# A hybrid SSD, attention and expert layer: input loads, weight splits, bias split and one store put in other places

## The edit

Six things are put in other places or on other engines. The four tiles of x are loaded ahead of all weights, and the first two weight chunks are split behind the copies of h. Weight chunk 8 is split ahead of the first attention unit. The two subtractions of the bias split run on GpSimd, and the first bf16 cast stands ahead of the first mixed tile on ScalarE. The last normed tile is stored by SP's queue, between the fourth and fifth load of the first expert's up weights, and no longer by ScalarE's. The count of tokens per expert goes to another PSUM bank (3 in place of 2), and is signalled and copied together with the last tile's places.

```diff
--- before.py
+++ after.py
@@ -474,11 +474,8 @@
 
         @block.sync
         def _(sp):
-            def load_x(j):
+            for j in range(NT):
                 sp.dma_start(xres[:, j, :], x_v[:, j, :]).then_inc(x_loaded[j], 16)
-
-            load_x(0)
-            load_x(1)
 
             def load_params():
                 with nc.allow_non_contiguous_dma(reason="small parameters by partition"):
@@ -495,9 +492,6 @@
                         sp.dma_start(dst, src.to_broadcast([P, src.shape[1]])).then_inc(late_params_loaded, 16)
 
             for m in range(IN_CHUNKS):
-                if m == len(V_CHUNKS):
-                    load_x(2)
-                    load_x(3)
                 if m == IN_RING:
                     load_params()
                 if m >= IN_RING:
@@ -566,7 +560,10 @@
             store_hn(2)
 
             sp.wait_ge(mixed, 2 * NT)
-            for k in (0, 1, 2, 4, 5, 6):
+            for k in (0, 1, 2, 4):
+                load_up(0, k)
+            store_hn(NT - 1)
+            for k in (5, 6):
                 load_up(0, k)
             sp.wait_ge(norm_turned, 2 * NT + 1)
             for j in (2, 3):
@@ -678,6 +675,12 @@
             assert n == N_CONSTS
 
 
+
+            for q in range(1, PIECES):
+                rows = slice(0, PIECES * E) if q == 1 else slice(q * E, PIECES * E)
+                pool.wait_ge(bias_piece, 1 if q == 1 else PIECES)
+                nc.gpsimd.tensor_tensor(bias_rows[rows, :], bias_rows[rows, :], bias_tab[rows, :], ALU.subtract).then_inc(bias_rest, 1)
+
             def limit(name, value):
                 reg = pool.alloc_register(name)
                 pool.reg_mov(reg, value)
@@ -791,11 +794,9 @@
                 act.wait_ge(x_loaded[j], 16)
                 square_of_tile(j, j)
                 root_of_tile(j)
-                if j == 1:
-                    split_in(0)
-                    copy_h(0)
-                    split_in(1)
-                    copy_h(1)
+                if 1 <= j < 3:
+                    copy_h(j - 1)
+                    split_in(j - 1)
             copy_h(2)
             copy_group(G_V)
             copy_h(3)
@@ -818,7 +819,7 @@
                 elif g == G_QK + 6:
                     act.wait_ge(lam_dots, 1)
                     nc.scalar.activation(lam_s[:, 2:4], lam_s[:, 0:2], ACT.Exp).then_inc(lam_exps, 1)
-                if g % 2 and g < G_XBC - 1:
+                if g % 2:
                     split_in(5 + (g - G_QK) // 2)
             act.wait_ge(cum_args, 1)
             nc.scalar.activation(dts[:, 8:11, :], dts[:, 8:11, :], ACT.Exp).then_inc(cum_exp, 1)
@@ -853,8 +854,6 @@
                 if u + 1 < UNITS:
                     exp_unit(u + 1)
                 copy_w(u)
-                if u == 0:
-                    split_in(8)
                 if u % AH == 2 and u > AH:
                     square_o(u // AH - 1)
                 elif u % AH == 3 and u < UNITS - 1:
@@ -940,13 +939,13 @@
                                          ACT.Copy).then_inc(half_copied, 1)
 
             copy_y(2)
+
+            act.wait_ge(bias_rows_loaded, 16 * 2 * PIECES)
+            act.wait_ge(ssd_turned, NT)
+            nc.scalar.activation(bias_tab, bias_rows[0:PIECES * E, :], ACT.Copy).then_inc(bias_piece, 1)
             copy_mixed(0)
             norm_y(3)
             norm_mixed(0)
-
-            act.wait_ge(bias_rows_loaded, 16 * 2 * PIECES)
-            act.wait_ge(ssd_turned, NT)
-            nc.scalar.activation(bias_tab, bias_rows[0:PIECES * E, :], ACT.Copy).then_inc(bias_piece, 1)
             copy_y(3)
             copy_mixed(1)
             norm_mixed(1)
@@ -961,9 +960,6 @@
             nc.scalar.activation(bias_tab[rows, :], bias_rows[rows, :], ACT.Copy).then_inc(bias_ready, 1)
             copy_mixed(3)
             norm_mixed(3)
-
-            act.wait_ge(normed, 2 * NT)
-            act.dma_start(hn_v[:, NT - 1, :], hrow[:, (NT - 1) % 2, :]).then_inc(hn_stored[(NT - 1) % 2], 16)
 
             turned = ps[:, 6:8, :].rearrange("p a n -> p (a n)")
 
@@ -1378,10 +1374,10 @@
                 last = mm(ps[:, 3, j * E:(j + 1) * E], strict[:], chosen[:, j, :], start=True, stop=(j == 0))
                 if j:
                     last = mm(ps[:, 3, j * E:(j + 1) * E], ones[:], earlier[:, j, :], start=False, stop=True)
+                if j == NT - 1:
+                    mm(ps[:, 3, NT * E:(NT + 1) * E], ones[:], earlier[:, j, :], start=True, stop=False)
+                    last = mm(ps[:, 3, NT * E:(NT + 1) * E], ones[:], chosen[:, j, :], start=False, stop=True)
                 last.then_inc(placed, 1)
-                if j == NT - 1:
-                    mm(ps[:, 2, NT * E:(NT + 1) * E], ones[:], earlier[:, j, :], start=True, stop=False)
-                    mm(ps[:, 2, NT * E:(NT + 1) * E], ones[:], chosen[:, j, :], start=False, stop=True).then_inc(placed, 1)
 
             turn_rows(1, 0)
             mix(2, 0)
@@ -1643,12 +1639,10 @@
             dve.wait_ge(gain_spread, 1)
             norm_rows(0)
             norm_rows(1)
-            split_in(0)
-            split_h(0)
-            split_in(1)
-            norm_rows(2)
-            split_h(1)
-            norm_rows(3)
+            for j in range(2):
+                split_h(j)
+                split_in(j)
+                norm_rows(j + 2)
             split_h(2)
             split_h(3)
             split_in(2)
@@ -1723,6 +1717,7 @@
             link(v.tensor_copy(dts[:, 8, :], ps[:, 7, 0:NHT]))
             link(v.tensor_copy(dts[:, 10, :], ps[:, 7, NHT:2 * NHT]))
             v.tensor_tensor(dts[:, 9, :], d[10], d[8], ALU.subtract).then_inc(cum_args, 1)
+            split_in(8)
 
             def conv(t):
                 dve.wait_ge(projected, G_XBC + t + 1)
@@ -1769,8 +1764,6 @@
                 if u % AH == 1 and u > AH:
                     keep_o(u // AH - 1)
                 weigh(u)
-                if u == 1:
-                    split_in(8)
                 if u % 2:
                     conv(u // 2)
                 if u % AH == 0 and u:
@@ -1926,6 +1919,8 @@
 
                 link(v.tensor_copy(val_tab[:, j, 0:1, 2], rankv[:, j, 0:1]))
                 dve.wait_ge(placed, j + 1)
+                if j == NT - 1:
+                    link(v.tensor_copy(counts, ps[:, 3, NT * E:(NT + 1) * E]))
                 link(v.scalar_tensor_tensor(prod, ps[:, 3, j * E:(j + 1) * E], 1.0, chosen[:, j, :], ALU.add, ALU.mult))
                 v.tensor_scalar(by_expert[:, j, 0:E], prod, -1.0, None, ALU.add).then_inc(pos_ready, 1)
                 dve.wait_ge(pos_ready, j + 1)
@@ -1942,16 +1937,11 @@
             choose(0)
             rms(NT + 1, D, NORM_EPS)
             norm_mixed(1)
-            dve.wait_ge(bias_piece, 1)
-            v.tensor_tensor(bias_rows[0:PIECES * E, :], bias_rows[0:PIECES * E, :], bias_tab, ALU.subtract).then_inc(bias_rest, 1)
             add_mixed(2, 1)
             choose(1)
             place_tokens(0)
             rms(NT + 2, D, NORM_EPS)
             norm_mixed(2)
-            rows = slice((PIECES - 1) * E, PIECES * E)
-            dve.wait_ge(bias_piece, PIECES)
-            v.tensor_tensor(bias_rows[rows, :], bias_rows[rows, :], bias_tab[rows, :], ALU.subtract).then_inc(bias_rest, 1)
             add_mixed(3, 0)
             dve.wait_ge(mix_turned, 2 * NT)
             link(v.memset(xg[:, KD * E:], 0.0))
@@ -2047,8 +2037,6 @@
                 link(v.tensor_tensor(gates[:], gates[:], small[:, 0:NT].unsqueeze(2).to_broadcast([P, NT, TOPK]), ALU.mult))
 
             def rank_experts():
-                dve.wait_ge(placed, NT + 1)
-                link(v.tensor_copy(counts, ps[:, 2, NT * E:(NT + 1) * E]))
 
                 link(v.scalar_tensor_tensor(key, counts, float(E), iota[:, 0:E], ALU.mult, ALU.subtract))
                 link(v.tensor_scalar(key[:, 0:1], key[:, 0:1], 1e6, None, ALU.add))
```

## The program it belongs to

```python
h = rms_norm(x, g_mix)
proj = h @ w_in                                   # z, xbc, dt, q, k, v
y_ssd = ssd_mixer(...)                            # causal conv, chunked scan, gated norm
y_att = diff_attn_mixer(...)                      # 4 heads, two softmaxes each, causal
x = x + concat([y_ssd, y_att]) @ w_out
x = x + moe_ffn(rms_norm(x, g_ffn), ...)          # 32 experts, top 4, w_up 1024x2048, w_down 1024x1024
gate = sigmoid(rms_norm(x, g_ple) @ w_ple_gate)
x = x + (p @ w_ple_proj) * gate
return rms_norm(x, g_final)
```

## The kernel as it stood

| what | value |
|---|---|
| time, 3 runs | median 1391.6 us (1390.71 to 1392.21) |
| the profiled execution | 1390.71 us, its span 1388.9 us |
| granted TensorE clock over the span | 0.981 |
| PE busy | 1307.1 us (94%) |
| DVE busy | 464.2 us (33%) |
| ACT busy | 270.3 us (19%) |
| POOL busy | 103.7 us (7%) |
| moved by DMA | 460.12 MB, 331 GB/s in the mean |

### Its profile

The page is one execution under the profiler, slowest core; times in us unless marked ns, Lnnn a source line. Parts: engine busy times, 40 slices in busy tenths (PEclk is TensorE's granted clock), DMA queues, the critical chain, the costliest instruction groups (busy, mean ns, idle before and its releaser), DMA issues.

```text
span 1388.9 us, 19439 instructions
## 1 busy us (share of the span) xinstructions
PE 1307.1 (94%) x7232; PEld 568.0 (41%) x7232; DVE 464.2 (33%) x1107; ACT 270.3 (19%) x435; POOL 103.7 (7%) x122
## 2 busy tenths in 40 slices
PE   7999999969999989999999999999999999999986
PEld 6776777743333323323223232233232232323365
DVE  5349875748611111202112111112121211112366
ACT  4334662511100100101000000001000100000435
POOL 1000000000110000000001100000000110000000
PEclk9999999959999999999999999999999999999988
DMA  7412024188999999999999999999999999999851
GB/s 207 140 61 92 31 64 141 46 318 333 417 416 418 417 416 416 415 405 417 418 417 418 417 417 417 416 416 417 417 417 417 417 418 416 416 416 397 322 214 61
DMA packets 106109, 460.12 MB, mean 331 GB/s; under 512 B 20194, under 2 KB 28922, under 8 KB 72819
## 3 DMA queue, kind: packets, MB, share of 16 engines
q1 hardware_dynamic: 99200, 442.23, 79.5%
q0 software_dynamic: 6720, 16.80, 3.1%
q10 hardware_dynamic: 146, 0.53, 0.1%
HBM read 449.41 MB, written 14.68 MB: 334 GB/s over the span
## 4 chain that ended last, share of the span: by engine, by line
PE 63%; DMA 26%; DVE 6%; ACT 4%; issue 2%; SPq 0%; DVEq 0%; POOLq 0%; ACTq 0%
PE ps L1441 45%; DMA ring<-in_w_up_dram 21%; PE ps L1152 8%; DMA ring<-in_w_down_dram 4%; PE ps L1419 2%; PE ps L1559 1%; PE ps L1329 1%; PE ps L1323 1%; DVE xres L2184 1%; DMA hn_rows<-work 1%; PE ps L1199 1%; DMA ring<-in_w_in_dram 1%; DMA zs<-hn_rows,gather_idx 1%; PE ps L1534 1%; PE ps L1119 0%
## 5 line engine op out<-in xcount | busy, mean ns | idle before, releaser
L1441 PE MATMUL ps<-ring,qkT 128*64 128x512 f32 (+1 forms) x2944 | 586.6, 600 | 31.2 <-DMA ring<-in_w_up_dram 30.5
L1441 PEld LDWEIGHTS ps<-ring,qkT 128*64 128x64 f32 (+1 forms) x2944 | 164.0, 129 | 413.4 <-issue 338.0
L1441 PE MATMUL ps<-ring,xbcT 128*64 128x512 f32 (+1 forms) x1856 | 296.1, 510 | 3.1 <-DMA ring<-in_w_down_dram 3.0
L2028 DVE TENSOR_SCALAR qkT<-ps 128x512 f32<-128x512 f32 (+2 forms) x32 | 26.4, 825 | 506.2 <-PE ps L1441 506.1
L1441 PEld LDWEIGHTS ps<-ring,xbcT 128*64 128x64 f32 (+1 forms) x1856 | 91.0, 125 | 185.8 <-issue 166.0
L706 POOL DMA_INDIRECT y_rows<-zs,scatter_idx x46 | 47.3, 1028 | 862.1 <-ACT zs L992 405.3
L978 ACT ACTIVATE qkT<-ps 128x512 f32<-128x512 f32 (+2 forms) x33 | 23.3, 707 | 350.1 <-PE ps L1419 350.1
L1983 DVE TENSOR_REDUCE slot_tok<-ps 128x1 f32<-128x2 f32 (+1 forms) x34 | 5.5, 161 | 232.3 <-PE ps L1413 232.3
L983 ACT ACTIVATE xbcT<-ps 128x512 f32<-128x512 f32 (+2 forms) x32 | 22.5, 704 | 300.8 <-PE ps L1419 300.8
L696 POOL DMA_INDIRECT zs<-hn_rows,gather_idx x48 | 51.1, 1064 | 340.7 <-issue 302.0
L992 ACT ACTIVATE zs<-ps 128x512 f32<-128x512 f32 (+2 forms) x32 | 22.5, 704 | 271.0 <-PE ps L1441 263.2
(11 more groups left out here) (362 smaller groups left out, 1220.2 us busy)
## 6 DMA issues: line engine op xcount, KB each, us to landing
ring<-in_w_up_dram SPq DMA_DIRECT2D x256, 1024.0 KB, 20.6
ring<-in_w_down_dram SPq DMA_DIRECT2D x128, 1024.0 KB, 24.6
ring<-in_w_in_dram SPq DMA_DIRECT2D x12, 1024.0 KB, 5.9
ring<-y_rows SPq DMA_DIRECT2D x3, 2048.0 KB, 9.5
ring<-in_w_out_dram SPq DMA_DIRECT2D x4, 1024.0 KB, 5.1
ring<-in_w_ple_gate_dram SPq DMA_DIRECT2D x4, 1024.0 KB, 9.8
xres<-in_x_dram SPq DMA_DIRECT2D x4, 512.0 KB, 7.4
ring<-y_rows SPq DMA_DIRECT2D x4, 512.0 KB, 5.6
```

Source lines behind the costliest of these rows:

```text
L1441: last = mm(ps[p * g.rows:(p + 1) * g.rows, bank, 0:n], stationary, moving[:, p * n:(p + 1) * n], start=start, stop=stop, skip_group_check ...
L2028: v.tensor_scalar(gate, ps[:, 0:banks, 0:BANK:2], SWIGLU_LIMIT, None, ALU.min).then_inc(gate_clamped, 1)
```

## On the chip

New time over old: 1.0072, so slower.

| kernel | median | runs | ratio to before, 95% interval |
|---|---|---|---|
| before | 1391.9 us | 1390.71 to 1392.77 | |
| changed | 1401.57 us | 1401.27 to 1402.87 | 1.0072 (1.0055 to 1.0087) |

The change made the kernel 9.7 us slower. The forecast was 1389.3 us, with a range up to 1393.0.

A forecast was written before the change was run, and what follows sets the result against it. Only the first 304 us change, with TensorE mostly busy; the expert stream behind, at 417 GB/s, carries gain or loss through whole. Start +2.4, attention -0.6, routing -4.1 make -2.3: 1389.3 us, range 1386.0 to 1393.0.

The forecast's parts named there:

- The step that failed: Routing: two bias subtractions of 3.3 us go from VectorE to idle GpSimd; last normed tile ready 2.7 us earlier.
- What VectorE shed: Routing: first subtraction's removal gains about 0.7 us, the second's, which delayed the third tile's choice, about 2.
- GpSimd needs 7 us or more and slows VectorE: Strongest way to slower: each subtraction this long, store waits as before, only the start's loss left, 1394 us; slower 0.16.
- The store: Routing, last normed tile: 8.84 us beside six queued expert loads should become about 7.5 behind four.
- the down loads would start 5 us earlier: Routing: bias table done before 278 us, so down loads start earlier, keeping the gather at 7.40 us or less.
- The start: Front: 1 MB more goes first, 2.5 us partly hidden; TensorE waits for second chunk's low half mid first group; +2.4 us.
- Chunk 8's early split: Attention: a 1.8 us TensorE wait goes, the 1.6 us wait before the first scores grows about 1.2; -0.6 us.

## Review

### Why the prediction was wrong

**The main cause is that GpSimd's subtraction blocks VectorE, and it was placed where VectorE carried the critical path.** The step that failed is the one that moved the two subtractions of the bias split to GpSimd, "which idles", and booked 2.7 us of gain up to the last normed tile with no price for what they do to VectorE. From the last sums of the scan to that tile the kernel took 48.04 us in place of 41.98, so 6.06 us more. While GpSimd runs its tensor_tensor of 3072 columns (6.05 us), an addition of VectorE with both inputs in SBUF, in the scan's last tile, took 5.75 us in place of 0.69. TensorE waited 4.7 us for what follows, and came back at the lower clock. With the subtractions back on VectorE, the rest of the change kept, the kernel took 1395.97 us in place of 1401.57: 5.6 of the 9.7 us. With the same subtraction cut into 24 instructions it took 1397.43 us, although GpSimd then worked 12.25 us in place of 6.05 on the first one.

Lengths within the profiled executions, in us, show the block and what it drew after it:

| kernel | scan's last sums to last normed tile | scan's last sums to end of the last bias cast | last normed tile to gather issued |
|---|---|---|---|
| before | 41.98 | 34.31 | 9.92 |
| changed | 48.04 | 38.17 | 13.32 |
| changed, subtractions back on VectorE | 41.20 | 33.53 | 15.61 |
| changed, subtractions in 24 pieces | 39.93 | 32.51 | 15.94 |
| changed, store back in ScalarE's queue | 47.17 | 37.74 | 10.64 |
| before, subtractions alone on GpSimd | 42.79 | 32.55 | 9.92 |

The bias table was late only where the block stood on the scan's last tile. GpSimd's greater length alone didn't make it late: with 12.25 us for the first subtraction it was finished 1.8 us sooner behind the scan's sums than before.

**The granted clock nearly doubled the damage.** The windows of the changed kernel show it (from:to, us, then busy us and instructions of TensorE's products, its weight loads, VectorE, ScalarE and GpSimd, then the clock, the DMA share and GB/s):

```profile
254.00:260.00 6.00, 1.27 (x5) 0.65 (x4) 5.29 (x14) 2.15 (x8) 0.00 (x0) 0.81 0.04 6
260.00:263.00 3.00, 3.00 (x15) 3.00 (x16) 1.45 (x2) 0.20 (x1) 0.00 (x0) 0.50 0.62 223
263.00:268.00 5.00, 5.00 (x19) 4.42 (x19) 2.55 (x11) 2.68 (x5) 0.00 (x0) 0.50 0.17 69
268.00:273.00 5.00, 5.00 (x18) 2.81 (x16) 1.45 (x3) 4.95 (x3) 0.00 (x0) 1.00 0.27 108
```

After the wait of 4.7 us TensorE stood at 1.2 GHz (0.50) from 260 to 268 us. Twelve products of the output projection took 3.94 us there, and 2.75 at full clock. Together with the turns and the router's products that is about 4.4 us on top of the 5.06 of the block. When the product behind it had ended, the delay had grown from 3.5 to 12.6 us.

**What VectorE shed was worth 1.3 to 3 us by the traces, against 2.7 forecast.** After the block, up to the last normed tile, the delay of the changed kernel fell from 12.6 to 9.6 us, so 3.0 came back. With the subtractions in pieces, where the block is nearly gone, the stretch to that tile was 2.05 us shorter than before; 0.78 of this is there too with the subtractions on VectorE, so the shedding itself gave 1.3 there. The block outweighed the gain.

**"GpSimd needs 7 us or more and slows VectorE" was named as the strongest way to slower, but mis-sized.** It was given 1394 us, as if it only took the gain away. That a 6 us instruction turns one 0.69 us addition into 5.75 and that the clock then halves was not in it. Nor was it in the prediction that ScalarE's cast, moved ahead, releases GpSimd at 247 us and not behind the first mixed tile's norm. With the subtractions alone on GpSimd in the kernel before, the cast left in its old place, VectorE was held for 5.79 and 4.30 us too, and the kernel took 1391.45 us against 1392.3, ratio 0.9995. That the cast's place makes this difference is read from the timelines; it was not run by itself.

**The store was mis-sized with the wrong sign.** The prediction let the last normed tile's store take 7.5 us behind four expert loads in SP's queue, less than the 8.84 it took beside six loads from ScalarE's. It took 12.24 us, and 14.53 and 14.87 in the two kernels in which the tile was ready sooner. With ScalarE's queue given back it took 9.56. In SP's queue it landed 22.1, 22.2 and 22.3 us after the end of the last bias cast (307.88 after 285.77, 300.97 after 278.77, 301.71 after 279.42), however early the tile was ready: that cast lets the expert loads start, and the store stood behind them. So in the changed kernel the block reached the gather through the late bias table as well. The Trainium skill, page "DMA: Bandwidth & Descriptors", section "Queues, rings and completion order", says that each DMA engine goes round between the queue rows it has work for, packet by packet; the 9.56 for 12.24 us agrees. In the time of the kernel the give-back showed as 1.2 us only, not clear of noise. Where the tile is ready early the store's queue should count for more: with the subtractions back on VectorE the gather was issued 15.61 us behind the tile, for 9.92 before. Both put back together was not run. That the down loads would start 5 us earlier missed too: the last cast of the bias ended at 285.8 us, 7.4 later than before, behind GpSimd's second subtraction (until 279.86) and the VectorE work that it held.

**The start cost what was forecast, but not in the way that was forecast.** The forecast was +2.4 us: part of the 2.5 us for the extra megabyte hidden, and a wait for the second weight chunk's low half inside the first group. The start alone changed gave 1394.05 us against 1391.84, so +2.2. But the first weight chunk came 2.85 us later (11.95 for 9.10) and its own low half was split 2.85 later, so nothing was hidden up to there. TensorE's wait of 4.2 us stood ahead of the group, for the first chunk, as the chain of waits of the changed kernel shows (start us, us, what):

```profile
2.85 9.10 DMA ring<-in_w_in_dram
...
13.91 2.30 DVE in_lo L1637
...
16.35 8.53 PE ps L1148 x24
```

Before, it had waited 2.1 us there, for the low half of h, which now was ready ahead of the chunk. The second chunk's low half was ready at 21.53 us, just as the group came to it at 21.61. The group started 1.8 us later and took 8.53 us in place of 7.36, with more of its products at the lower clock, so it ended 2.98 us later. That the sum came out near is luck in part.

**Chunk 8's early split was forecast at -0.6 us, and it gave nothing that can be told.** Alone it took 1391.43 us against 1391.84, ratio 0.9996 with 1 inside its interval. The wait of 1.8 us inside attention fell away and the one ahead of the scores grew by 1.0, to 2.6, close to the 1.2 forecast. Behind the wait of 2.6 us the granted clock of the changed kernel fell to 0.67 in the mean of 99 to 104 us, and the next twelve products took 4.43 us in place of 2.96:

```profile
99.00:104.00 5.00, 4.91 (x17) 3.55 (x17) 2.14 (x8) 0.84 (x5) 0.00 (x0) 0.67 0.53 200
```

This price is not fixed to the longer wait. Of the five kernels that wait 2.6 us there, four took 4.40 to 4.54 us for these products and one (subtractions back on VectorE) 2.96 at full clock; of the three that wait 1.6 us, two took 2.96 and 2.97 and one (before, with the subtractions alone on GpSimd) 4.41. So that the clock ate the gain is likely, but not shown.

**Open.** Of the delay of 11.76 us at the first expert 10.2 were left at the end. Where the expert stream gives 1.6 us back was not looked into; in the traces of the six other kernels the delay at the end was between 0.3 us more and 1.2 less than the delay at the first expert. The other bank for the counts was not run alone; in the trace it made VectorE wait 0.76 us at the last tile's places, while the store was still on its way, so it cost nothing there.

### What to carry to other kernels

Work given to an idle GpSimd isn't free for VectorE: find out which VectorE operations with two SBUF inputs, or casts from SBUF to SBUF, will stand beside it, and whether TensorE waits for one of them. If it must run there, cut it into short instructions, or let the event that releases it come at a place where VectorE has slack. A small store on which the next stage waits belongs in a queue that holds no large loads ahead of it: behind them its landing went by the loads, and a tile that was ready 9 us earlier was stored only 6 to 7 us earlier. A long wait of TensorE can cost about as much again in clock, as the 4.7 us did here.

### What the runs showed of the hardware

- GpSimd's float32 subtraction of 3072 columns with a bf16 second input took 6.03 to 6.05 us, on 96 partitions as on 32; VectorE took 3.35 us for the same. In 24 pieces of 128 columns it took 0.425 us each in the median, 12.25 us in all while VectorE worked beside it. The Trainium skill, page "GPSIMD Engine Reference", section "Elementwise — side-by-side cycle accounting", gives 4497 ns against 2293 for a float32 addition of 2048 columns, 1.96 times; here it was 1.8 times.
- The block hits even a cast of 4 columns (4.38 us for 0.17), but not MAX8 (0.20) or an operation with one input in PSUM (0.69), which ran at their usual length beside GpSimd. Beside the pieces of 128 columns the same cast took 0.37 us, and a TENSOR_SCALAR of 2 columns 0.33 for 0.17.
- A store of 0.5 MB took 8.71 to 9.56 us from a queue of its own with six loads of 1 MB issued ahead of it in another queue (five kernels), and 12.24 to 14.87 behind four of them in their queue (three kernels).
- TensorE stood at 1.2 GHz (0.50) for some 8 us after a wait of 4.7 us. After waits of 1.6 or 2.6 us in the same place of the kernel the clock fell in five traces of eight and stayed at full in three.
